# A hybrid encoder layer on eight cores: another order of the attention and gating work, and two sets of row transposes moved from TensorE to DMA

**Trace summary.** How to read it: one execution, slowest core, us unless ns; L and a number is a source line. 1 busy time by engine, 2 the same in 40 slices (tenths; PEclk the granted TensorE clock), 3 DMA queues, 4 the chain that set the end, 5 groups by cost and what they waited for, 6 DMA issues and landing times.

```text
span 1561.7 us, 33125 instructions; the slowest of 8 cores (1550.4 to 1561.7 us)
## 1 busy us (share of the span) xinstructions
PE 1484.3 (95%) x11136; PEld 989.4 (63%) x11136; DVE 904.7 (58%) x1745; ACT 716.6 (46%) x1308; POOL 421.5 (27%) x800
## 2 busy tenths in 40 slices
PE   3589999999989999999999999999999999999996
PEld 2246565565647676685867758576685867758573
DVE  1467676666746465463745647465563745647464
ACT  2456665766554344352533525244352534525242
POOL 3146777776551111110210101111110210100101
PEclk9799999999989999999999999999999999999998
DMA  9746676753379503032230322213032230312022
GB/s 181 144 95 137 148 149 137 168 125 114 82 147 211 126 18 105 18 96 61 59 103 17 99 58 56 74 46 106 15 98 62 58 102 18 99 35 52 29 50 68
DMA packets 94806, 139.30 MB, mean 89 GB/s; under 512 B 66448, under 2 KB 68656, under 8 KB 92592
## 3 DMA queue, kind: packets, MB, share of 16 engines
q1 hardware_dynamic: 86400, 100.69, 21.6%
q0 software_dynamic: 8240, 36.49, 15.6%
HBM read 124.62 MB, written 33.55 MB: 101 GB/s over the span
## 4 chain that ended last, share of the span: by engine, by line
PE 80%; DVE 6%; issue 5%; DMA 4%; ACT 3%; POOL 1%; DVEq 0%; SPq 0%; ACTq 0%; POOLq 0%
PE ps L621 19%; PE ps L612 16%; PE ps L608 15%; PE ps L630 7%; PE ps L550 6%; PE ps L583 6%; PE ps L510 3%; DMA x<-x 2%; PE ps L525 2%; DVE hR L932 1%; DVE sg L929 1%; DMA bs2x<-mT 1%; DVE t L903 1%; PE ps L539 1%; ACT sg L750 1%
## 5 line engine op out<-in xcount | busy, mean ns | idle before, releaser
L608 PE MATMUL ps<-cT,upg 128*128 128x258 bf16 x2816 | 374.2, 274 | 0.0
L612 PE MATMUL ps<-cT,upv 128*128 128x256 bf16 x2816 | 364.9, 272 | 6.6 <-DVE uT L917 6.6
L621 PE MATMUL ps<-dn,uT 128*128 128x512 bf16 x1408 | 309.1, 379 | 0.0
L608 PEld LDWEIGHTS ps<-cT,upg 128*128 128x128 bf16 x2816 | 274.7, 98 | 43.6
L612 PEld LDWEIGHTS ps<-cT,upv 128*128 128x128 bf16 x2816 | 272.9, 97 | 46.1 <-issue 10.5
L728 ACT ACTIVATE t<-ps,convp 128x256 f32<-128x256 f32 x352 | 196.3, 561 | 201.2 <-PE ps L608 193.2
L951 POOL TENSOR_SCALAR ss<-ss 128x1 f32<-128x1 f32 (+1 forms) x112 | 21.5, 192 | 937.8 <-ACT sg L754 395.8
L621 PEld LDWEIGHTS ps<-dn,uT 128*128 128x128 bf16 x1408 | 137.8, 98 | 162.4
L903 DVE SCALAR_TENSOR_TENSOR t<-ps,convp,t 128x256 f32<-128x256 f32 x352 | 169.3, 481 | 102.9 <-ACT t L728 102.3
L905 DVE SCALAR_TENSOR_TENSOR t<-ps,convp,t 128x256 f32<-128x256 f32 x352 | 170.2, 483 | 38.0 <-DVE t L903 1.4
L735 ACT ACTIVATE ge<-t 128x256 bf16<-128x256 f32 x352 | 144.3, 410 | 54.9 <-DVE t L905 54.1
(11 more groups left out here) (112 smaller groups left out, 1518.5 us busy)
## 6 DMA issues: line engine op xcount, KB each, us to landing
x<-x SPq DMA_DIRECT2D x32, 512.0 KB, 4.7
hmid<-x SPq DMA_DIRECT2D x32, 512.0 KB, 7.3
hA<-hmid SPq DMA_DIRECT2D x32, 512.0 KB, 4.5
hR<-hmid SPq DMA_DIRECT2D x32, 512.0 KB, 4.2
out<-hR SPq DMA_DIRECT2D x32, 512.0 KB, 3.0
xT<-xT POOLq DMA_DIRECT2D x16, 512.0 KB, 7.3
upg<-w_up POOLq DMA_DIRECT2D x4, 1024.0 KB, 14.2
upv<-w_up POOLq DMA_DIRECT2D x4, 1024.0 KB, 14.5
```

The lines of the kernel that those rows point to most:

```text
L608: mm = pe.matmul(ps(b)[:, 0:PW + 2], up[gi, 0][:, k, o:o + 128], cT[:, k, LH - 1:LH + PW + 1], start=k == 0, stop=k == 7)
L612: mm = pe.matmul(ps(b + 1)[:, 0:PW], up[gi, 1][:, k, o:o + 128], cT[:, k, LH:LH + PW], start=k == 0, stop=k == 7)
L621: mm = pe.matmul(ps(b), uT[:, ci, ts], dn[:, ci, half * 512:half * 512 + 512], start=ci == 0, stop=ci == NFC - 1)
```

**Old kernel.**

| what | value |
|---|---|
| time, median of 3 runs | 1789.21 us (1565.03 to 1835.91) |
| profiled execution, own time | 1563.29 us |
| its span on the slowest core | 1561.7 us (1550.4 to 1561.7 over the cores) |
| TensorE (PE) busy | 1484.3 us, 95% |
| VectorE (DVE) busy | 904.7 us, 58% |
| ScalarE (ACT) busy | 716.6 us, 46% |
| GpSimd (POOL) busy | 421.5 us, 27% |
| chain that ended last, by engine | PE 80%, DVE 6%, issue 5%, DMA 4%, ACT 3%, POOL 1% |

**Computes.**

```python
def reference(x, p, ...):
    h = x                                             # (16, 2048, 1024) f32
    a = rmsnorm(h, g_mix)
    z = a @ w_in                                      # q 512 | k 128 | v 128 | zu 512 | zv 512
    attn_o = windowed_gqa(q, k, v, sink)              # 8 query heads, 2 kv heads, blocks of 128, window +-128, ALiBi
    sgu_o  = chunked_sgu(zu, zv, ln_g, ln_b, w_s, b_s)  # gelu(zu) * (128x128 mix of layernorm(gelu(zv)) + b)
    merged = concat([rmsnorm(attn_o, g_attn), rmsnorm(sgu_o, g_sgu)])
    h = h + merged @ w_out
    c = rmsnorm(h, g_ffn)
    gate, val = split(c @ w_up)                       # 2816 each
    gate = dwconv3_centred(gate, conv_w, conv_b)      # over positions
    h = h + (gelu(gate) * val) @ w_down
    pg = sigmoid(rmsnorm(h, g_ple) @ w_ple_gate)
    h = h + (p @ w_ple_proj) * pg
    return rmsnorm(h, g_final)
```

**Modification.** Stage 1 gets three written lists of jobs instead of a rule: FIRST does the attention of the first seven blocks, up to the fourth pair, ahead of most of their gating; STEADY is the loop; LAST ends stage 1 and holds the first ten U jobs of the MLP instead of two. The side jobs (masks, norms, loads, stores) now stand in these lists at fixed places. T and all TURN jobs become DMA transposes on the SyncE queue; the copies of VectorE and ScalarE go, and so do their PSUM banks. The merged rows of a block lie in one tile, of which the first eight blocks have one each; `kz` and `va` have three buffers instead of two, and four `xT` tiles are loaded at the start. The input weights come as four tensors (kv, q, zv, zu) in the order of their use. The bias product of MIX uses 128 rows, of which 112 are zero, instead of 16. Loads of `w_up` begin at the fifth step of the loop; those of `w_down` wait for the end of UVZ.

```diff
@@ -36,13 +36,44 @@
 UPG = [(0, 4), (4, 4), (8, 4), (12, 4), (16, 3), (19, 3)]
 RMS_EPS = 1e-6
 LN_EPS = 1e-5
-CK, CV, CZ = 512, 640, 768
+DNA = 5
 LH = 16
-PE_TURNED = 5
-
-MIXING = [("T", -3), ("RB", 0), ("KV", 0), ("MIX", -2), ("SC", -1, 0), ("SC", -1, 1), ("Q", 0, 0), ("Q", 0, 1),
-          ("SC", -1, 2), ("MIX", -1), ("OUT", -3), ("SC", 0, 0), ("T", -2), ("PV", -1), ("SC", 0, 1), ("SC", 0, 2),
-          ("UVZ", 0), ("UVZ", 1), ("PV", 0), ("OUT", -2)]
+
+
+STEADY = [("KV", 0), ("MIX", -2), ("SC", -1, 0), ("LN_B", -1), ("NORM_SGU", -2), ("MASK", -1, 0), ("T", -2), ("MASK", -1, 1), ("SC", -1, 1),
+          ("STORE_H", -4), ("STATS", 1), ("Q", 0, 0), ("MIX", -1), ("Q", 0, 1), ("SC", -1, 2), ("LOAD_X", 4), ("MASK", -1, 2), ("OUT", -3),
+          ("T", -1), ("MASK", 0, 0), ("NORM_SGU", -1), ("SC", 0, 0), ("PV", -1), ("SC", 0, 1), ("SC", 0, 2), ("MASK", 0, 1), ("NORM_ATT", -1),
+          ("UVZ", 0), ("MASK", 0, 2), ("PV", 0), ("LN_A", 0), ("RB", 1), ("NORM_ATT", 0), ("STORE_H", -3), ("LOAD_XT", 2), ("UVZ", 1), ("LN_B", 0),
+          ("LN_A", 1), ("LOAD_X", 5), ("OUT", -2)]
+FIRST = [("KV", 0), ("Q", 0, 0), ("DIAG", 1), ("RB", 0), ("Q", 0, 1), ("KV", 1), ("RB", 1), ("SC", 0, 1), ("MASK", 0, 1), ("MASK", 0, 2),
+         ("SC", 0, 2), ("Q", 1, 0), ("STATS", 2), ("Q", 1, 1), ("SC", 1, 0), ("SC", 1, 1), ("PV", 0), ("SC", 1, 2), ("NORM_ATT", 0), ("MASK", 1, 0),
+         ("SC", 2, 0), ("MASK", 1, 1), ("MASK", 1, 2), ("KV", 2), ("RB", 2), ("PV", 1), ("SC", 2, 1), ("MASK", 2, 0), ("MASK", 2, 1), ("SC", 2, 2),
+         ("MASK", 2, 2), ("Q", 2, 0), ("Q", 2, 1), ("NORM_ATT", 1), ("STATS", 3), ("SC", 3, 0), ("PV", 2), ("SC", 3, 1), ("SC", 3, 2),
+         ("NORM_ATT", 2), ("SC", 4, 0), ("MASK", 3, 0), ("MASK", 3, 1), ("MASK", 3, 2), ("SCALE_WZ", 0), ("SC", 4, 1), ("SCALE_WZ", 1),
+         ("MASK", 4, 0), ("SC", 4, 2), ("SC", 5, 0), ("PV", 3), ("MASK", 4, 1), ("KV", 3), ("UVZ", 0), ("RB", 3), ("MASK", 4, 2), ("MASK", 5, 0),
+         ("NORM_ATT", 3), ("SC", 5, 1), ("LN_A", 0), ("SETUP_BIAS",), ("NORM_ATT", 4), ("Q", 3, 0), ("PV", 4), ("Q", 3, 1), ("MASK", 5, 1),
+         ("MASK", 5, 2), ("SC", 5, 2), ("UVZ", 1), ("LN_B", 0), ("PV", 5), ("MIX", 0), ("SC", 6, 0), ("LN_A", 1), ("MASK", 6, 0), ("LOAD_XT", 4),
+         ("NORM_SGU", 0), ("SC", 6, 1), ("UVZ", 2), ("SC", 6, 2), ("NORM_SGU", 1), ("MASK", 6, 1), ("LN_B", 1), ("NORM_ATT", 5), ("MIX", 1),
+         ("LN_A", 2), ("UVZ", 3), ("MASK", 6, 2), ("SCALE_WOUT",), ("NORM_ATT", 6), ("LN_B", 2), ("PV", 6), ("OUT", 0), ("T", 0), ("MIX", 2),
+         ("LN_A", 3), ("UVZ", 4), ("LOAD_XT", 5), ("T", 1), ("LN_B", 3), ("OUT", 1), ("MIX", 3), ("NORM_SGU", 2), ("LN_A", 4), ("STORE_H", 0),
+         ("NORM_SGU", 3), ("UVZ", 5), ("LN_B", 4), ("UVZ", 6), ("LN_A", 5), ("LOAD_X", 8), ("T", 2), ("STORE_H", 1), ("T", 3), ("NORM_SGU", 4),
+         ("LN_B", 5), ("LOAD_X", 9), ("NORM_SGU", 5), ("T", 4), ("STORE_H", 2), ("MIX", 4), ("LN_A", 6), ("STATS", 4), ("OUT", 2), ("MIX", 5),
+         ("T", 5), ("STORE_H", 3), ("LOAD_X", 10), ("LN_B", 6), ("OUT", 3), ("LOAD_X", 11), ("LN_A", 7), ("UVZ", 7), ("OUT", 4), ("LN_B", 7),
+         ("STORE_H", 4), ("LOAD_X", 12)]
+LAST = [("KV", 15), ("MIX", 28), ("SC", 29, 0), ("LN_B", 29), ("NORM_SGU", 28), ("MASK", 29, 0), ("T", 28), ("MASK", 29, 1), ("SC", 29, 1),
+        ("STORE_H", 26), ("LOAD_A", 0), ("LOAD_A", 1), ("Q", 15, 0), ("MIX", 29), ("Q", 15, 1), ("SC", 29, 2), ("MASK", 29, 2), ("OUT", 27),
+        ("T", 29), ("MASK", 30, 0), ("NORM_SGU", 29), ("SC", 30, 0), ("PV", 29), ("SC", 30, 1), ("SC", 30, 2), ("STORE_H", 27), ("MASK", 30, 1),
+        ("NORM_ATT", 29), ("NORM_A", 0), ("UVZ", 30), ("MASK", 30, 2), ("PV", 30), ("LN_A", 30), ("NORM_A", 1), ("LOAD_A", 2), ("LOAD_A", 3),
+        ("TURN", 0), ("TURN", 1), ("SC", 31, 0), ("SC", 31, 1), ("MASK", 31, 0), ("MASK", 31, 1), ("NORM_ATT", 30), ("UVZ", 31), ("LN_B", 30),
+        ("PV", 31), ("NORM_A", 2), ("LN_A", 31), ("OUT", 28), ("STORE_H", 28), ("NORM_ATT", 31), ("MIX", 30), ("LN_B", 31), ("NORM_SGU", 30),
+        ("NORM_A", 3), ("TURN", 2), ("TURN", 3), ("LOAD_DN", 0), ("LOAD_DN", 1), ("T", 30), ("OUT", 29), ("STORE_H", 29), ("MIX", 31),
+        ("NORM_SGU", 31), ("LOAD_UP", 5, 0), ("LOAD_UP", 5, 1), ("U", 0, 0), ("OUT", 30), ("STORE_H", 30), ("T", 31), ("U", 0, 1), ("U_END", 0, 0),
+        ("U", 0, 2), ("U_END", 0, 1), ("U", 0, 3), ("U_END", 0, 2), ("OUT", 31), ("STORE_H", 31), ("LOAD_A", 4), ("LOAD_A", 5), ("U", 0, 4),
+        ("U_END", 0, 3), ("U", 0, 5), ("U_END", 0, 4), ("U", 0, 6), ("U_END", 0, 5), ("U", 0, 7), ("U_END", 0, 6), ("U", 0, 8), ("U_END", 0, 7),
+        ("U", 0, 9), ("U_END", 0, 8), ("LOAD_GFIN",), ("LOAD_DN", 2)]
+OF_PAIRS = ("KV", "RB", "Q", "STATS", "LOAD_XT")
+TENSOR = ("KV", "RB", "Q", "SC", "PV", "UVZ", "MIX", "OUT", "U", "DN", "G", "P3")
+
 
 
 def group_of(ci):
...
@@ -94,79 +112,31 @@
         count[0] += 1
 
     put("SETUP")
+    own = set(FIRST) | set(LAST) | {("LOAD_X", n) for n in range(8)} | {(a, i) for a in ("STATS", "LOAD_XT") for i in range(4)}
+    for j in FIRST:
+        put(*j)
     fill = [(gi, part) for gi in range(5) for part in range(2)]
     scales = [(gi, part, k) for gi in range(5) for part in range(2) for k in range(8)]
-    loaded = 0
...
+    for i in range(NPAIR - 1):
+        if i >= 4 and fill:
+            put("LOAD_UP", *fill.pop(0))
+        for m, j in enumerate(STEADY):
+            at = j[1] + (i if j[0] in OF_PAIRS else 2 * i)
+            if not (0 <= at < (NPAIR if j[0] in OF_PAIRS else NBLK)) or (j[0], at, *j[2:]) in own:
+                continue
+            if j[0] in ("SC", "MASK") and j[2] not in keys_of(at):
+                continue
+            put(j[0], at, *j[2:])
+            if i >= 4 and m % 5 == 4 and scales and 80 - len(scales) < 72 - 8 * len(fill):
                 put("SCALE_UP", *scales.pop(0))
...
-    later(3, "LOAD_DN", 2)
+    for j in LAST:
+        put(*j)
 
     for w in range(NW):
-        for ci in range(2 if w == 0 else 0, NFC):
-            if ci == 4:
+        for ci in range(sum(j[0] == "U" for j in LAST) if w == 0 else 0, NFC):
+            if ci == (10 if w == 0 else 4):
                 put("LOAD_R", 2 * w)
                 put("LOAD_R", 2 * w + 1)
                 put("LOAD_PT", w)
@@ -183,8 +153,8 @@
                 put("U_END", w, ci - 1)
...
-    at, pair = {}, 0
+    at, turn = {}, 0
     for j in jobs:
-        name = j[0]
-        if name in ("KV", "RB", "MIX", "T", "SC", "PV", "UVZ", "OUT", "U", "P3") or (name == "TURN" and j[1] < PE_TURNED):
-            at[j] = 2 * (pair % 4)
-            pair += 1
-        elif name in ("Q", "DN", "G"):
-            if j[-1] == 0:
-                at[j] = 2 * (pair % 4)
-                pair += 1
-            else:
-                at[j] = at[(name, j[1], 0)]
+        if j[0] in ("Q", "DN", "G") and j[2] == 1:
+            at[j] = at[j[0], j[1], 0]
+        elif j[0] in TENSOR:
+            at[j] = 2 * (turn % 4)
+            turn += 1
     return at
 
...
+    wkv = at("wkv", 0, [8, 256], BF16)
+    wq = after("wq", [8, 512], BF16)
+    wz = [after("wz", [8, 512], BF16) for _ in range(2)]
     wout = after("wout", [8, D], BF16)
-    dn = at("dn", 0, [NFC, D], BF16)
+
+    cT_r = [at("cT", 4608 * j, [8, PW + 32], BF16) for j in range(2)]
+    ge_r = [after("ge", [PW], BF16) for _ in range(2)]
+    dn_b = after("dn", [NFC - DNA, D], BF16)
...
+    end[0] = U_OFF + 13 * 4096
+    xT_x = [after("xT", [8, PW], BF16) for _ in range(2)]
+    mrg_x = [after("mrg", [D], BF16) for _ in range(8)]
+    assert end[0] <= Y_OFF
...
 
-            if b < PE_TURNED:
-                w.wait_ge(c_copied, b + 1)
-            else:
-                slot = b % 4
-                w.wait_ge(cT_in[slot], 16 * sum(1 for t in range(PE_TURNED, b + 1) if t % 4 == slot))
+            w.wait_ge(cT_in[b % 4], 16 * (b // 4 + 1))
...
-                    qT, kz = qT_r[(n // 2) % 2], kz_r[(kb // 2) % 2]
+                    qT, kz = qT_r[(n // 2) % 2], kz_r[(kb // 2) % 3]
...
-                    mm.then_inc(t_made)
+                    pe.matmul(ps(b), bs2x, ind16, start=False, stop=True, skip_group_check=True).then_inc(mix_made)
                 elif name == "OUT":
                     n, b = job[1], bank[job]
-                    q.wait_ge(m_copied, n + 1)
+                    q.wait_ge(mT_in[n % 2], 16 * (n // 2 + 1))
                     for half in range(2):
                         take(b + half, (h_added, n + 1))
                         for k in range(8):
                             q.wait_ge(wout_scaled, k + 1)
                             mm = pe.matmul(ps(b + half), mT_r[n % 2][:, k, :], wout[:, k, half * 512:half * 512 + 512], start=k == 0, stop=k == 7)
                     mm.then_inc(out_made)
-                elif name == "TURN" and job[1] < PE_TURNED:
-                    n, b = job[1], bank[job]
-                    take(b, (c_copied, n + 1))
-                    q.wait_ge(cb_done, n + 1)
-                    pb = ps(b).bitcast(BF16)
-                    for c in range(8):
```

(140 more changed lines are left out.)

105 lines of the change are left out of this document (43 added, 62 removed).

**Outcome.** Change in run time: +1.5%.

The changed kernel takes 1587.97 us (median of 4 runs, 1582.40 to 1592.68). Its ratio to the kernel before is 1.0152, with a 95% interval of 1.0091 to 1.0212: slower, where faster was forecast. The profiled execution took 1582.40 us; its slowest core is core 2 with a span of 1580.9 us.

The account below looks back on a forecast made before the run. TensorE was taken as the bound of the loop, busy 279.51 of 280 us from 120 to 400 us, so only work leaving it saves time there. The sum was 1563 - 26 - 17 - 8 + 6 = 1518 us, range 1490 to 1550 us.

Parts of the forecast that it names:

- the start: Up to 120 us: fewer first weights needed and early attention of four pairs save 17 us of about 50.
- the seam: Where attention ends and the MLP begins: ten U jobs among the last blocks fill most of 10.4 us idle, 8 us.
- the transposes: Merged rows and first MLP blocks in stage 1: transposes leave the full TensorE for DMA, about 26 us off the end.
- The give-back of 6 us: Transposes that land late among loads, at a DMA share of 0.62 already, cost 6 us.
- The rival in the forecast: SyncE's queue delays transposes, OUT loses about 3 us in 16 steps, start idles 20 us more; near 1600 us; slower: 0.10.

**Why the prediction was wrong.**

**The outcome.** The forecast was 1518 us, 45 us less than before, as the sum of three gains (17 us at the start, 26 us for transposes taken from TensorE, 8 us at the seam between attention and MLP) and 6 us given back. The kernel became 1.5% slower. Two of the gains came, smaller than forecast; the third turned into a loss of 31 us.

**The main cause** is that work which TensorE waits for now goes by DMA while megabytes of weights go by DMA. In the changed kernel 5.1 MB of `w_down` and `w_up` were issued at 447 to 452 us of the slowest core; the transpose of block 30's merged rows, issued in between, landed after 33.84 us instead of the median 4.1, and TensorE stood still for 34.5 us. Meanwhile the DMA engines moved one small packet of the transposes for each large one of the loads (87 and 87 from 460 to 470 us), so the transpose ended only when the loads did. From the last KV job to the first DN job (the seam) the kernel before takes 91.0 us (mean of the cores), the changed one 122.0. With the bytes of these loads cut to 0.7 MB and all other work kept, 96.8 us. With the bytes of the loop's `w_up` loads cut to one eighth as well, the kernel took 0.976 of the changed kernel's time and 0.991 of the time before. The kernel before with nothing changed but its transposes on DMA became 1.0% slower by itself, so the loss does not need the new lists of jobs; they have a share in it, as the give-back below shows.

The loads are not the whole miss. The forecast was 0.971 of the time before, the changed kernel took 1.015 of it, and with small loads 0.991 is left. So about half of the miss goes with the loads; the rest is a gain at the start, a price of the transposes and a gain at the seam that were all forecast too high.

**The step that failed: the seam.** The forecast read 10.4 us of idle time and a clock of 0.93 there, and let ten U jobs fill it. It did not ask which transfers are needed in the same microseconds as the loads of `w_down`, which now wait for the end of UVZ. The kernel before already had the burst, as its slowest core shows from 460 to 480 us with a DMA share of 0.97:

```profile
460.00:480.00 20.00, 16.18 (x131) 10.24 (x129) 7.78 (x16) 7.12 (x12) 5.35 (x11) 1.00 0.97 218
```

There, the last transposes and the first MLP turns were TensorE's, and no wait of TensorE behind 120 us names a DMA. One transfer did reach it by way of VectorE: on the slowest core a store of residual rows took 15.66 us beside the loads, and TensorE waited 3.1 us behind it:

```profile
463.88 15.66 DMA hmid<-x
479.63 0.43 DVE uT L917
480.06 0.14 issue
480.19 1.49 PE ps L612 x8
```

The kernel before with small loads was not run, so how much it would gain is open; this trace shows 3 us. With the changed kernel's merged rows of the last two blocks taken back to TensorE, the seam still took 115.4 us (1.0117 of the time before), because the MLP rows of block 3, turned by DMA too, then waited 33.92 us. Putting the loads behind the last transpose halved the seam's loss (1.0076), and a read of the residual rows then took 41.98 us. What stands behind the burst changes with the order; the burst stays.

**The term that was mis-sized: the transposes.** The forecast read 22.8 us of busy time for the merged rows' transposes behind 120 us, 3 us for those ahead of it, 3.1 us for the MLP's and 4.7 us of waits, and took 26 us of these 33.6. The busy time counts overlap: four transposes are busy for 0.40 us, but the timeline of TensorE in the kernel before shows the next instructions 0.23 us after they start, and the eight of a block from 206.91 to 207.37 us:

```profile
206.91 0.40 PE L574 MATMUL ps<-ident,aos 128*128 128x128 bf16 x4
207.14 0.39 PE L574 MATMUL ps<-ident,sgs 128*128 128x128 bf16 x4
207.37 0.90 PE L539 MATMUL ps<-va,E 128*128 128x65 bf16 x24
```

That is 0.46 us a block, 14.7 us for 32 blocks, about half of what was counted. The loop gave less still: with the transposes alone on DMA a step of two blocks fell from 25.06 to 24.35 us where undisturbed, which is 0.36 us a block and 11 us for 32. Why it is 0.36 and not 0.46 is open. (In the changed kernel most undisturbed steps take 24.04 to 24.5 us.)

**The give-back of 6 us** for transposes that land late among loads was the right thought at the wrong size and place. In the loop, too, the loss is not an even share of each step. On the slowest core one step took 30.3 us; its chain shows a load of `x` of 11.71 us (the median of its kind is 4.5), issued just after a `w_up` load of 1 MB at 132.41 us, then softmax, mask and PV behind it:

```profile
133.08 11.71 DMA x<-x
...
146.07 1.01 ACT E L647
...
147.18 0.70 DVE E L786
...
148.01 1.48 PE ps L524 x24
```

This is no transpose: `x` came by DMA before, too. But the new lists leave the load less time. In the kernel before it is issued 15.8 us before ScalarE reads the rows (138.9 and 154.7 us), in the changed one, on a core without the long step, 7.3 us (131.3 and 138.6 us). With the `w_up` loads of the loop alone made small, this step took 24.0 us on every core, so the loss needs the loads. The share of the new order is argued from these times; no run gave this load its old place.

Such steps fall on some cores and not on others, at different places, and the metric takes the core that was hit most: the last KV jobs lie 14.8 us apart, 4.8 us before. With small `w_up` loads in the loop they lie 5.9 us apart.

**The rival in the forecast,** transposes that wait in SyncE's queue behind stores and loads, with 3 us lost in each of 16 steps at OUT, plus a worse start, ending near 1600 us, had the right sign and the right transfers, but neither the place nor the wait: most of it was one wait at the seam, the weight loads came from GpSimd's queue, the stores waited behind the transpose, and the start became better.

**What held: the start.** The sixth KV job starts at 159.8 us (mean of the cores), 170.2 before: about 10.5 us of the 17, of which some 3 us are the transposes of the eight blocks ahead of it (0.36 us each, an estimate). The first KV job is held by its `xT` load to 16.9 us, and attention then waits on ScalarE for 8.0 us. With both sets of weight loads small the sixth KV job starts at 157.3 us.

**What stays open.** Even with both sets of loads small the seam took 6.6 us more than before, where 8 us less was forecast, with 8.2 us in one wait for transposed rows on the core looked at; how much of it is the plain landing time of a transpose and how much is stores of residual rows was not taken apart. Which order of loads would keep the gain without cutting bytes was not tried.

**What to carry to other kernels.**

Before moving work from a full engine to DMA, list what else is on DMA in the stretch where each result is needed, and look for bursts, not for the mean share: a share of 0.62 over the loop said nothing of 5 MB issued in 5 us at its end. Price what is removed from TensorE by the distance between starts in the timeline, not by the sum of busy time of short instructions; here even that was high (0.46 us a block, 0.36 in the step). Look at all cores: with TensorE's loop free of waits for DMA the cores left it 4.8 us apart, with transposes by DMA 15 us apart, and the last one sets the end.

**What the runs showed of the hardware.**

A DMA transpose of 128 x 1024 bf16 can hold the queue that issues it. The issue of block 30's transpose took 29.71 us (the median is 1.24), so that the store behind it started 30 us late as well. It was the second in the queue: the transpose of MLP rows ahead of it, issued at 447.33 us in 1.23 us, landed only at 481.7 us. All eight cores show it (25.7 to 29.8 us). With block 30 turned on TensorE the transpose of the MLP rows had none ahead of it, and its issue took 1.22 us although it landed after 33.92 us. So it seems to be unfinished work ahead in the same queue that holds the issue of a transpose, and not the loads as such; a plain store behind the late transpose in that run took 0.33 us to issue.

The packets say why the transpose came last. On the queue that carries the transposes the kernel before moved 86,400 packets, the changed kernel 125,472: 39,072 more with 37 more transposes, 1,056 for each, or 66 on each of 16 engines. Between 440 and 490 us the weight loads' queue moved 5.24 MB (the four loads of 5,120 KB) in 576 packets, 36 on each engine:

```profile
q0 software_dynamic: 576, 5.24, 60.0%
```

While both queues have work, their packets go one for one. From 460 to 470 us, with nothing but the loads and the two transposes under way, the loads' queue moved 87 packets and the transposes' queue 87, all of the latter under 512 bytes (packets, MB, share of the engines' time):

```profile
q0 software_dynamic: 87, 1.60, 98.2%
q1 hardware_dynamic: 87, 0.02, 1.7%
```

So each small packet takes its turn with a large one, and 66 small ones cannot be through before 36 large ones are. The Trainium skill's page "DMA: Bandwidth & Descriptors", section "Queues, rings and completion order", says the same: each DMA engine goes round the queues that have work, one packet at a time. The trace agrees, with 87 packets against 87, and in that the last weight load landed at about 481.1 us (issued at 451.92, 29.2 us to landing) and the two transposes at 481.7 and 482.6 us.

The late read of residual rows (41.98 us), in the kernel with the loads behind the last transpose, fits it too. From 484 to 522 us on its slowest core:

```profile
q0 software_dynamic: 452, 5.72, 88.0%
q1 hardware_dynamic: 443, 1.62, 14.3%
```

No run changed the packet sizes alone.

TensorE's granted clock was 0.50 (the lower level, 1.2 GHz) from 460 to 480 us, after it had run out of work, and 0.86 in the next 20 us.
